# One kernel of two transformer blocks: second attention's matmul order, with five smaller reorderings

**Profile.** One profiled execution on the slowest core, in us unless ns is written; L12 is line 12 of the kernel. 1 busy time (PEld: TensorE's weight loads), 2 busy tenths in 40 slices (PEclk: granted clock), 3 DMA queues, 4 the chain that ended last, 5 costly groups with the idle time before them and its releaser, 6 DMA issues.

```text
span 1749.6 us, 23023 instructions
## 1 busy us (share of the span) xinstructions
PE 1672.2 (96%) x7756; PEld 1331.1 (76%) x7756; DVE 1015.7 (58%) x2010; ACT 702.8 (40%) x1331; POOL 77.3 (4%) x62
## 2 busy tenths in 40 slices
PE   6998899999998998889999999999999899999999
PEld 5777677778886775457888888887888788888887
DVE  7788766665466788824755553466454533333334
ACT  5364666663344334753433323224223333332322
POOL 0020000000000073110000000000000000000000
PEclk9999999999998998999999999999999999999999
DMA  6453434444321131002355554353333233333333
GB/s 239 156 156 112 145 121 162 151 145 150 97 88 58 49 85 37 1 13 85 139 193 194 194 193 133 108 192 92 97 91 101 65 108 96 96 96 97 96 96 109
DMA packets 56775, 202.82 MB, mean 116 GB/s; under 512 B 6576, under 2 KB 6704, under 8 KB 56560
## 3 DMA queue, kind: packets, MB, share of 16 engines
q1 hardware_dynamic: 56688, 201.68, 35.4%
HBM read 198.38 MB, written 2.10 MB: 115 GB/s over the span
## 4 chain that ended last, share of the span: by engine, by line
PE 84%; DVE 8%; ACT 5%; issue 2%; POOL 0%; SPq 0%; DMA 0%; DVEq 0%; POOLq 0%; ACTq 0%
PE bank L479 24%; PE bank L481 24%; PE bank L480 24%; PE bank L522 1%; PE bank L523 1%; PE bank L635 1%; PE bank L583 1%; DVE W_lo L1428 1%; DVE SB L2033 1%; PE bank L617 1%; ACT SB L1046 1%; DVE AW L1442 1%; PE bank L525 1%; PE bank L528 1%; PE bank L721 1%
## 5 line engine op out<-in xcount | busy, mean ns | idle before, releaser
L479 PE MATMUL bank<-H_hi,W_hi 128*128 128x512 f32 x1336 | 534.3, 400 | 11.4 <-ACTq L1089 6.2
L481 PE MATMUL bank<-H_hi,W_lo 128*128 128x512 f32 x1336 | 521.8, 391 | 0.0
L480 PE MATMUL bank<-H_lo,W_hi 128*128 128x512 f32 x1336 | 521.5, 390 | 0.0
L1428 DVE TENSOR_TENSOR W_lo<-RAW,W_hi 128x512 fp32r<-128x512 f32 x538 | 351.5, 691 | 201.5 <-ACT W_hi L914 185.9
L914 ACT ACTIVATE W_hi<-RAW 128x512 fp32r<-128x512 f32 x538 | 316.7, 625 | 268.5 <-PE bank L481 222.9
L479 PEld LDWEIGHTS bank<-H_hi,W_hi 128*128 128x128 f32 x1336 | 251.6, 188 | 81.8 <-issue 18.6
L480 PEld LDWEIGHTS bank<-H_lo,W_hi 128*128 128x128 f32 x1336 | 251.8, 188 | 54.9 <-issue 4.5
L481 PEld LDWEIGHTS bank<-H_hi,W_lo 128*128 128x128 f32 x1336 | 251.4, 188 | 53.3
L480 PE MATMUL bank<-A_lo,W_hi 128*128 128x512 f32 x352 | 136.9, 389 | 0.0
L479 PE MATMUL bank<-A_hi,W_hi 128*128 128x512 f32 x352 | 136.9, 389 | 0.0
L481 PE MATMUL bank<-A_hi,W_lo 128*128 128x512 f32 x352 | 136.9, 389 | 0.0
(11 more groups left out here) (263 smaller groups left out, 2038.1 us busy)
## 6 DMA issues: line engine op xcount, KB each, us to landing
RAW<-weights SPq DMA_DIRECT2D x269, 512.0 KB, 3.7
AW<-ada SPq DMA_DIRECT2D x100, 512.0 KB, 3.7
X<-x_t SPq DMA_DIRECT2D x4, 512.0 KB, 6.5
y_t<-X SPq DMA_DIRECT2D x8, 256.0 KB, 2.0
LW<-lru_w SPq DMA_DIRECT2D x1, 1024.0 KB, 12.8
QX<-QR SPq DMA_DIRECT2D x40, 16.0 KB
CROW<-crow SPq DMA_DIRECT2D x1, 512.0 KB, 10.8
ROPE<-rope SPq DMA_DIRECT2D x1, 512.0 KB, 13.5
```

The lines of the kernel that those rows point to most:

```text
L479: pe.matmul(dst, wh, ch(hi, k), start=(k == 0), stop=False)
L480: pe.matmul(dst, wh, ch(lo, k), start=False, stop=False)
L481: mm = pe.matmul(dst, wl, ch(hi, k), start=False, stop=(k == chunks - 1))
L1428: dve.tensor_tensor(W_lo[:, w], RAW[:, c:c + HALF], W_hi[:, w], ALU.subtract).then_inc(lo_done, 1)
```

**Timings so far.**

- time, median of 3: 1751.87 us (1750.71 to 1754.07)
- profiled execution: time, span: 1751.36 us, 1749.6 us
- PE busy: 1672.2 us (96%)
- DVE busy: 1015.7 us (58%)
- ACT busy: 702.8 us (40%)
- POOL busy: 77.3 us (4%)
- mean granted PE clock: 0.983

**Reference program.**

```python
merged = (sigmoid(m_rnn) * (y_rnn @ w_rnn_out) + sigmoid(m_attn) * (y_attn @ w_attn_out))
x = rms_norm(x + merged @ w_o, final_norm_g)
```

**Patch.**

1. PE, second attention: up to step 25 `qk(s+2)` stands in front of `turn_probs(s)`. `spread(s)` stays inside `turn_probs` up to step 27 and follows it from step 28. From step 26 on `qk(s+2)` with all four heads follows both.
2. End of the second attention: chunks 1 and 3 of step 31 are copied out by DVE (`pt_last`), and DVE makes step 31's `YA2_lo`.
3. ACT, first attention: `fill_hi(s-1, 1)` goes behind `heads_hi(s-1)`, and `exps(s+1)` in front of it. DVE's matching `YR_lo` (`fill_lo`) goes behind `y_out`.
4. ACT: all eight square roots stand in one place, behind the second half of tile `T_V+1`.
5. DVE: the first half of `split_lo(T_V+1)` goes in front of `rope1_out(7)`.
6. DVE: the `softplus` chain uses one fused operation per term instead of two.

```diff
@@ PE @@
-                    if c == min(2, len(keys) - 1) and s >= 16:
+                    if c == min(2, len(keys) - 1) and 16 <= s < 28:
                         spread(s)
...
-                    pe.wait_ge(pt_out, PT_COUNT[s] + c + 1)
+                    if s < 31:
+                        pe.wait_ge(pt_out, PT_COUNT[s] + c + 1)
+                    else:
+                        pe.wait_ge((pt_out, pt_last)[c % 2], (PT_COUNT[s], 0)[c % 2] + c // 2 + 1)
...
-                if 26 < s < 31:
-                    qk(s + 1, (3,))
-                turn_probs(s)
                 if s < 26:
                     qk(s + 2)
-                elif s < 30:
-                    qk(s + 2, (0, 1, 2))
+                turn_probs(s)
+                if s > 27:
+                    spread(s)
+                if 26 <= s < 30:
+                    qk(s + 2)
             pv(31)
-            pe.wait_ge(pt_out, PT_COUNT[32])
+            pe.wait_ge(pt_out, PT_COUNT[31] + 2)
+            pe.wait_ge(pt_last, 2)
@@ ACT @@
                     split_hi(Tile(T_V))
-                    roots_b(0, 3)
...
-            roots_b(3, 8)
+            roots_b(0, 8)
...
-                for c in range(len(keys)):
+                for c in range(0, len(keys), 1 if s < 31 else 2):
                     act.wait_ge(pt_mm, PT_COUNT[s] + c + 1)
...
                     fill_gate(s - 1, 1)
-                    fill_hi(s - 1, 1)
                 if s < 15:
                     split_hi(Tile(T_FILL + 2 * s + 2))
                 probs_out(s)
+                if s < 15:
+                    exps(s + 1)
                 if s:
                     heads_hi(s - 1)
+                    fill_hi(s - 1, 1)
                 if s < 15:
-                    exps(s + 1)
                     fill_gate(s, 0)
                     fill_hi(s, 0)
@@ POOL @@
-            for s in range(16, 32):
+            for s in range(16, 31):
@@ DVE @@
-            link(dve.memset(acc, 1.0 / 17))
+            link(dve.tensor_scalar(acc, s2, 1.0 / 17, None, ALU.mult))
             for odd in (15, 13, 11, 9, 7, 5, 3, 1):
-                link(dve.tensor_tensor(acc, acc, s2, ALU.mult))
-                link(dve.tensor_scalar(acc, acc, 1.0 / odd, None, ALU.add))
-            link(dve.tensor_tensor(acc, acc, s_, ALU.mult))
+                link(dve.scalar_tensor_tensor(out=acc, in0=acc, scalar=1.0 / odd, in1=s2 if odd > 1 else s_,
+                                              op0=ALU.add, op1=ALU.mult))
...
+            split_lo(Tile(T_V + 1), (0,))
             rope1_out(7)
-            split_lo(Tile(T_V + 1), (0,))
...
-                    dve.wait_ge(a_hi_done, y_n[0] + 1)
-                    dve.tensor_tensor(ch(YR_lo, j), ch(Y2, par), ch(YR_hi, j), ALU.subtract).then_inc(a_lo_done, 1)
-                    y_n[0] += 1
...
+            def fill_lo(kind, j):
+                if kind == "gr":
+                    dve.wait_ge(a_hi_done, y_n[0] + 1)
+                    dve.tensor_tensor(ch(YR_lo, j), ch(Y2, j % 2), ch(YR_hi, j), ALU.subtract).then_inc(a_lo_done, 1)
+                    y_n[0] += 1
...
                     y_out(s - 1)
+                    fill_lo(*FILL[s - 1][1])
                 if s < 15:
                     fill_out(t, *FILL[s][0])
+                    fill_lo(*FILL[s][0])
...
+            for c in (1, 3):
+                dve.wait_ge(pt_mm, PT_COUNT[31] + c + 1)
+                dve.wait_ge(pv_mm, 31)
+                dve.tensor_copy(ch(PT2, c), ps[PT_BANKS[1][c]][:]).then_inc(pt_last, 1)
             y_scaled(31)
+            dve.wait_ge(y_hi_done, 32)
+            dve.tensor_tensor(y_region(YA2_lo, 31), ..., y_region(YA_hi, 31), ALU.subtract).then_inc(y_lo_done, 1)
```

More of the change, by code:

```diff
@@ L341, in build @@
         pt_mm, pt_out, pv_mm, yt_out = sem("pt_mm"), sem("pt_out"), sem("pv_mm"), sem("yt_out")
+        pt_last = sem("pt_last")
         recip_done, spread_mm, spread_out = sem("recip_done"), sem("spread_mm"), sem("spread_out")
@@ L2068, in _ @@
                     minus_max(s + 2)
+            for c in (1, 3):
+                dve.wait_ge(pt_mm, PT_COUNT[31] + c + 1)
+                dve.wait_ge(pv_mm, 31)
+                dve.tensor_copy(ch(PT2, c), ps[PT_BANKS[1][c]][:]).then_inc(pt_last, 1)
             y_scaled(31)
+            dve.wait_ge(y_hi_done, 32)
+            dve.tensor_tensor(y_region(YA2_lo, 31), YT2[:, 2 * P:4 * P].rearrange("p (k t) -> p k t", k=2),
+                              y_region(YA_hi, 31), ALU.subtract).then_inc(y_lo_done, 1)
             def residual(t0, c0, layer, m, x0):
```

**Outcome.** Faster: a run takes 0.86% less time than it did.

The changed kernel takes 1739.17 us (median of 5 runs, 1732.47 to 1740.59) against 1751.87 (1750.71 to 1754.15): ratio 0.9914, 95% interval 0.9903 to 0.9925. The medians lie 12.7 us apart; the forecast was 17.9. The ratio, which goes by all runs, stands for 15.1 us (13.1 to 17.0): the five runs of the changed kernel spread over 8.1 us, and their mean is 1737.66. The profiled execution of the changed kernel is one of the quicker ones: 1736.45 us, span 1734.7, granted clock 0.985.

The account below looks back on a forecast made before the run. PE was short of work in both attentions, with DVE the bound from 705 to 740 us; -0.4 - 8.2 - 3.0 - 3.8 + 0.4 - 2.9 = -17.9 from 1751.87 gave 1734.0 us, range 1729 to 1743.

Parts of the forecast that it names:

- signs of being wrong: PE waiting for normalise in the first attention; PEclk at 0.5 after 680; steps 16 to 25 longer than now.
- The start: Softplus chain before the first norm: shorter, then PE waits for constants landing at 12.67; gain 0.4 us, bounds 0 and 1.7.
- Square roots and half split: Around the values tile before qk(0): the wait moves behind that tile, to the turned keys; gain 0, at most 0.36 us.
- First attention: PE's waits for the two gate lines go, 8.2 us, and the clock comes back, 3.0 us; bounds 4 and 12.
- a cover of 1.3 us: First attention: normalise(s+1), late next, would be done some 1.3 us before PE wants its step.
- Second attention, front: Steps 16 to 21: DVE's 5.4 us of waits for products go, 1.6 given back; gain 3.8 us, bounds 1.0 and 5.4.
- Clock in the second attention: Front: qk(18) cuts the idle before spread(16) to about 1.2 us, so clock stays high; otherwise only 1.0 us gain is left.
- the rival that the clock stays low: No clock back in the first attention, steps 16 to 18 slow as now: 1739.8 us in total; chance 0.25.
- Steps 22 to 25: Second attention: DVE stays the bound, products stand ahead of the chunks in steps 24 and 25; loss 0.4 us (0.1 to 1.0).
- Tail: Steps 26 to 31 of the second attention: shorter PE loop and shared last copies; gain 2.9 us, bounds 0 and 4.5.
- Behind the attention: From the attention output tile on, next norm and later: no step of the prediction named a gain; 0 us.
- step 26: Second attention, tail: this step loses 0.5 us because its pv waits behind the fourth product.

Follow-up runs that it names:

- e4: Kernel before with only the small parts 4, 5 and 6 (square roots in one place, early half split, fused softplus chain): 1752.49 us, ratio 0.9994.
- e1: Kernel before with part 3 alone (first attention: ACT's new order and DVE's YR_lo behind y_out): 1743.23 us, ratio 0.994.
- e2: Kernel before with one move alone: in steps 16 to 25 the score products of step s+2 go ahead of transposes and spread: 1752.61 us, ratio 1.0002.
- g2: Changed kernel with the old order in steps 16 to 25, plus filler (idle) products in the second attention: 1737.16 us, ratio 0.9912.
- f1: Changed kernel plus filler products (identity times identity, result unread) in PE's waits of the second attention: 1735.09 us, ratio 0.9897.
- g3: Fillers in second attention and norms except the first; score products of steps 16 to 21 split, two heads each side of the transposes; against changed kernel: 1725.50 us.
- e3: Kernel before with only the end of the second attention changed (part 1 from step 26 on, and part 2): 1750.11 us, ratio 0.9985.
- f2: Kernel before plus filler products in its own waits of the second attention: 1751.72 us, ratio 0.9992.
- f4: Changed kernel with the old order of steps 16 to 25 (score products behind transposes and spread), no fillers: 1737.94 us, ratio 0.9915.
- f3: Changed kernel plus filler products in PE's waits of the second attention and of the norms, the first included: 1728.57 us, ratio 0.9853.

**Why the prediction came out as it did.**

The total came into the range with a step in it that failed, and in the profile 3.6 us behind the attention, which no step had named, made up for part of that: so much of it is luck. All three signs of being wrong that the prediction names came: the wait for `normalise` once (1.4 us), the low level in the second attention, and steps 16 to 25 longer than before (52.4 us from `spread(16)` to the end of `pv(25)` against 50.8).

*The start.* 0.4 forecast, 1.54 in the profile, not told from zero in e4. The mechanism (late next are the constants) is shown; my term rested on one landing at 12.67 of a quantity that lies between 11.2 and 12.7.

*Square roots and half split.* 0 forecast, -0.04 in the profile. The wait of 2.03 us before the values tile went, and `qk(0)` now waits 1.80 us for DVE's turned keys, as argued.

*First attention.* 11.2 forecast, 9.9 in the profile (from -1.58 to -11.47), 9.3 timed in e1. The gate waits went as worked out. Between the landmarks PE's idle time fell by the 8.2 us that I had summed (12.17 to 4.00), but not by the same waits alone: the wait for `normalise` added 1.4, which I had named with a cover of 1.3 us that was gone in one step, and the wait before `qk(1)` fell from 2.38 to 1.04, which I had not seen. The 1.3 missing are in the clock: PE's busy time for the same 1113 matmuls fell by 1.7 (226.45 to 224.73) instead of 3.0, since by the clock 3.3 came back from 165 to 275 and 1.6 went from 153 to 158, at 0.69 behind the new wait before `qk(0)`.

*Second attention, front.* The step that failed is "With `qk(s+2)` ahead of the transposes, DVE finds the products ready when the transposes end, so up to 5.4 us of waits go". `score(s+2)` waits for the products and for the transposes of step s, and PE does both one after the other in either order: the wait falls only by what the products now fill of PE's wait in front of `spread`. In the changed kernel's profile, at the low level, DVE waits 6.0 us instead of 5.4; at full clock 2.8 instead of 4.9, and most of that came back as PE's wait for ACT's copies (5.1 instead of 1.8 in e2). I had counted the products' time in front of the transposes as a loss only in steps 20 and 21, and not at all that they had covered ACT's copies. 3.4 forecast with the loss of steps 22 to 25; 0.75 at full clock [g2 against f1], nothing timed.

*Clock in the second attention.* I took it to stay high behind an idle of 1.2 us. It fell behind waits of 0.67, 0.68, 1.05 and 0.82 that follow each other, for 10 us in the changed kernel's profile (671.9 to 682) and for 3.5 in e2's (683.8 to 687.5). In these two profiles the new order lost more to it than the old one (4.6 against 1.2 us), and twice the clock fell behind waits that the change made itself: 1.75 for ACT's copies before 687.56 and 1.75 for the score before 728.12. That the new order is the one that loses more is not shown, since the old one lost 6.1 in e1. This low clock is one half of the rival that the clock stays low: its total of 1739.8 is near the result, but its other half (no clock back in the first attention) came only in part: 1.7 of the 3.0 came back. On this the Trainium skill ("TensorE: Matmul & The Clock Gate", Part 1) calls the throttled state the default that activity releases; the fillers, which are activity alone, agree in the stretches shown, 1.00 in f1 and g3; the six in front of `spread(16)` in f1 ran at 0.50 before it rose.

*Steps 22 to 25.* A loss of 0.4 forecast; from the end of `pv(22)` to that of `pv(25)` it is 17.5 us before and 17.9 after, and at full clock 17.5 in g2 and 18.1 in f1.

*Tail.* 2.9 forecast, 2.5 timed in e3, 2.55 at full clock. At full clock (g2 against f2) step 26 lost 1.3 us instead of 0.5, since the fourth head's product waits for the first head's score, and the next four gave 3.7.

*Behind the attention.* 0 forecast, 3.6 in the profile, from the clock: up to the first pair behind the norm PE is busy 1.97 us less for the same 212 matmuls, behind it 1.64 less (905.99 to 904.35) for the same 3976. The parts add up in the timed runs: 9.3 + 0 + 2.5 + 0.1 = 11.9 against 12.7 by the medians, 13.8 against 15.1 by the ratios.

What stays open is what decides how long the clock stays low, or whether it falls: before `qk(1)` it held behind waits of 2.18 to 2.38 us in four profiles (the kernel before, e2, e3, f2) and fell behind 2.56 to 2.60 in three (e1, f4, g3), but in the second attention it fell behind 1.75. No run here separates that.

**What to carry to other kernels.**

When an instruction is moved on an engine that works in order, ask first which wait it covered where it stood: here 3.3 of the 4.3 us of waits that went came back where that cover was lost. A consumer that waits for two things of one engine gains by their exchange only as far as the one moved forward fills a wait of that engine. And where a busy engine's waits of 1 to 2 us are followed by its low clock, filling them with idle products was worth as much again here (13.7 us from the changed kernel to g3, with the split's part in it) as the whole change. Such fillers have to fit into the wait at the low level too: in f1 six of them pushed `spread(16)` back by 1.7 us.

**What the hardware showed that I had not expected.**

The clock's fall makes the time of one program scatter. Of 46 runs of the kernel before, beside e1 to e4 and f1 to f4, the 7 at a mean clock of 0.981 and the 5 at 0.982 took 1755.1 us on average, the 25 at 0.983 took 1752.4 and the 7 at 0.984 took 1751.3. Four of the five runs of g3 are at 0.999 and lie within 1.3 us, and the fifth, the profiled one, fell to 0.60 from 160 to 168 behind a wait of 2.60 before `qk(1)`; those of the changed kernel, at 0.982 to 0.988, spread over 8.1.

Fillers in front of the first norm's tiles did harm in f3: the first pair started at 22.41 us instead of 19.23 in the changed kernel and 20.01 in f1.
